# Level products of a blocked triangular inverse on two 64x64 quadrants of TensorE

## The diff under test

`Mn` and `Tm` become stacked like `Sm` and `X`, 128 x 4 x 64, without zero blocks. Each level product becomes two calls, rows 0 to 63 to output partitions 0 to 63, and rows 64 to 127 to output partitions 64 to 127: 64x64 stationary matrices on two diagonal quadrants of the array. ScalarE's copies write a half of the rows instead of a diagonal block, GpSimd's `first_t` works on 256 instead of 512 columns with a PAIR constant made for the stacked form and the stacked identity, and `take_over` clears only `Sb`.

```diff
-    out[PAIR] = -1.0 * ((r // 2 == c // 2) & (r > c))
+    out[PAIR] = -1.0 * ((r % CH // 2 == c % CH // 2) & (r % CH > c % CH))
...
-        k_nat, kn, kb, kbg, kg, vb, U, Mn, Tm, Sb = (nat(n) for n in (
-            "k_nat", "kn", "kb", "kbg", "kg", "vb", "U", "Mn", "Tm", "Sb"))
+        k_nat, kn, kb, kbg, kg, vb, U, Sb = (nat(n) for n in (
+            "k_nat", "kn", "kb", "kbg", "kg", "vb", "U", "Sb"))
...
-        ET, ES, MT, Sm, X = (nat(n, CH) for n in ("ET", "ES", "MT", "Sm", "X"))
+        ET, ES, MT, Sm, X, Mn, Tm = (nat(n, CH) for n in ("ET", "ES", "MT", "Sm", "X", "Mn", "Tm"))
...
-                    ins = act.copy(diag(Mn, c), tiles(LEV)[0:CH, :, c * CH:(c + 1) * CH])
+                    ins = act.copy(Mn[c * CH:(c + 1) * CH, :, :], tiles(LEV)[0:CH, :, c * CH:(c + 1) * CH])
...
-                        ins = act.copy(diag(Tm, c), tiles(NAT)[0:CH, :, c * CH:(c + 1) * CH])
+                        ins = act.copy(Tm[c * CH:(c + 1) * CH, :, :], tiles(NAT)[0:CH, :, c * CH:(c + 1) * CH])
...
-                link(pool.tensor_tensor(Tm[:, :, :], Mn[:, :, :], const(PAIR), mul))
-                pool.tensor_tensor(Tm[:, :, :], Tm[:, :, :], const(IDENT), ALU.add).then_inc(s["tm0"], 1)
+                link(pool.tensor_tensor(Tm[:, :, :], Mn[:, :, :], const(PAIR, 0, CH), mul))
+                pool.tensor_tensor(Tm[:, :, :], Tm[:, :, :], const(STACK_B, CH, CH), ALU.add).then_inc(s["tm0"], 1)
...
-                for b in (Mn, Tm, Sb):
-                    ins = pool.memset(b[:, :, :], 0.0)
-                ins.then_inc(s["zeroed"], 1)
+                pool.memset(Sb[:, :, :], 0.0).then_inc(s["zeroed"], 1)
...
-                        ins = mm(ps[:, LEV, t * CH:(t + 1) * CH], Mn[:, t, :], Sm[:, t, :], start=True, stop=True)
+                        for c in range(2):
+                            r = slice(c * CH, (c + 1) * CH)
+                            ins = mm(ps[r, LEV, t * CH:(t + 1) * CH], Mn[r, t, :], Sm[r, t, :], start=True, stop=True)
...
-                        ins = mm(ps[:, LEV, (T + t) * CH:(T + t + 1) * CH], Tm[:, t, :], X[:, t, :], start=True, stop=True)
+                        for c in range(2):
+                            r = slice(c * CH, (c + 1) * CH)
+                            ins = mm(ps[r, LEV, (T + t) * CH:(T + t + 1) * CH], Tm[r, t, :], X[r, t, :], start=True, stop=True)
```

## What the kernel has to compute

```python
m = jnp.where(strict, jnp.einsum('nbhid,nbhjd->nbhij', kb, k) * dmat, 0.0)
t_inv = lax.linalg.triangular_solve(m + eye, jnp.broadcast_to(eye, m.shape), left_side=True, lower=True)
u = jnp.einsum('nbhij,nbhjd->nbhid', t_inv, v * beta[..., None])
w = jnp.einsum('nbhij,nbhjd->nbhid', t_inv, kb * jnp.exp(G)[..., None])
```

## The kernel as it stood

| | |
|---|---|
| Median of 3 runs | 1157.45 us (1155.19 to 1160.23) |
| Profiled execution, own time | 1164.28 us |
| Its span, slowest core (core 0) | 1162.5 us |
| Spans of the other cores | 1144.2 to 1157.6 us |
| TensorE busy, share of the span | 1022.6 us, 88% |
| GpSimd, VectorE, ScalarE busy | 617.6, 540.1, 511.8 us |
| Mean granted TensorE clock, core 0 | 0.953 |

### Profiler output for the unedited kernel

The page is one execution under the profiler, slowest core; times in us unless marked ns, Lnnn a source line. Parts: engine busy times, 40 slices in busy tenths (PEclk is TensorE's granted clock), DMA queues, the critical chain, the costliest instruction groups (busy, mean ns, idle before and its releaser), DMA issues.

```text
span 1162.5 us, 14689 instructions; the slowest of 8 cores (1144.2 to 1162.5 us)
## 1 busy us (share of the span) xinstructions
PE 1022.6 (88%) x5112; PEld 772.4 (66%) x5112; DVE 540.1 (46%) x927; ACT 511.8 (44%) x1112; POOL 617.6 (53%) x553
## 2 busy tenths in 40 slices
PE   2777669899999999999999999999689998798876
PEld 0221236787878878787878877787457876576654
DVE  1013265545446364554436366335434345338966
ACT  1231124445454544445454556344244443346654
POOL 2002254757657575756657588467646566533222
PEclk9898779899999999999999999999889998899999
DMA  9899914535445555545455458577567666368996
GB/s 254 284 297 293 274 55 112 159 106 135 124 126 139 129 132 135 139 115 132 126 134 140 130 155 213 157 185 195 130 162 216 175 186 187 108 163 258 265 289 198
DMA packets 137597, 200.83 MB, mean 173 GB/s; under 512 B 11293, under 2 KB 63766, under 8 KB 136884
## 3 DMA queue, kind: packets, MB, share of 16 engines
q1 hardware_dynamic: 129024, 184.59, 57.1%
q10 hardware_dynamic: 8052, 14.66, 4.7%
q0 software_dynamic: 448, 0.65, 0.4%
HBM read 197.20 MB, written 2.66 MB: 172 GB/s over the span
## 4 chain that ended last, share of the span: by engine, by line
PE 65%; DMA 14%; DVE 8%; POOL 5%; issue 3%; ACT 2%; SPq 1%; ACTq 0%; POOLq 0%; DVEq 0%
PE ps L1820 26%; PE ps L1845 15%; DMA wide_raw<-in_ada_w 8%; PE ps L1495 4%; PE ps L1559 3%; PE ps L1571 3%; PE ps L1804 3%; POOL wlo L506 3%; DMA raw<-in_w_out 2%; PE ps L1632 2%; DVE cacc L932 2%; PE ps L1814 1%; PE ps L1618 1%; PE ps L1840 1%; DVE wlo L506 1%
## 5 line engine op out<-in xcount | busy, mean ns | idle before, releaser
L506 POOL TENSOR_TENSOR wlo<-raw,whi 128x512 fp32r<-128x512 f32 x250 | 343.6, 1388 | 250.5 <-ACT whi L499 250.1
L1820 PE MATMUL ps<-whi,H 128*128 128x512 f32 x892 | 330.1, 419 | 35.1 <-POOL wlo L506 24.6
L499 ACT ACTIVATE whi<-raw 128x512 fp32r<-128x512 f32 x404 | 243.4, 630 | 191.9 <-PE ps L1820 112.3
L1820 PEld LDWEIGHTS ps<-whi,H 128*128 128x128 f32 x892 | 174.2, 195 | 83.9 <-POOL wlo L506 29.2
L506 DVE TENSOR_TENSOR wlo<-raw,whi 128x512 fp32r<-128x512 f32 x154 | 143.8, 939 | 177.5 <-ACT whi L499 177.0
L1820 PE MATMUL ps<-wlo,H 128*128 128x512 f32 x446 | 180.1, 404 | 0.0
L506 POOL TENSOR_TENSOR Ol<-raw,Oh 128x512 fp32r<-128x512 f32 x69 | 92.4, 1348 | 51.7 <-ACT Oh L499 51.6
L1845 PE MATMUL ps<-H,whi 128*128 128x512 f32 x352 | 118.1, 417 | 0.0
L1804 PE MATMUL ps<-wide_raw,cz 128*32 128x512 f32 x256 | 71.3, 781 | 45.2 <-DMA wide_raw<-in_ada_w 43.6
L1820 PEld LDWEIGHTS ps<-wlo,H 128*128 128x128 f32 x446 | 87.3, 196 | 14.0 <-issue 0.7
L1463 POOL TENSOR_TENSOR H<-xT,H 128x512 fp32r<-128x512 f32 x16 | 23.1, 1458 | 122.6 <-ACT H L820 122.6
(11 more groups left out here) (306 smaller groups left out, 1744.3 us busy)
## 6 DMA issues: line engine op xcount, KB each, us to landing
raw<-in_w_in SPq DMA_DIRECT2D x384, 256.0 KB, 3.3
wide_raw<-in_ada_w SPq DMA_DIRECT2D x64, 512.0 KB, 10.0
raw<-in_ada_w SPq DMA_DIRECT2D x64, 256.0 KB, 3.6
raw<-in_w_out SPq DMA_DIRECT2D x40, 256.0 KB, 7.3
raw<-in_w_proj_a SPq DMA_DIRECT2D x24, 256.0 KB, 3.3
raw<-in_w_proj_b SPq DMA_DIRECT2D x20, 256.0 KB, 5.7
sig<-in_x ACTq DMA_DIRECT2D x4, 1024.0 KB, 12.0
gA<-in_w_out SPq DMA_DIRECT2D x12, 256.0 KB, 7.2
```

Source lines behind the costliest of these rows:

```text
L499: act.activation(by_block(part(n, 0)), by_block(landing(n)), ACT.Copy).then_inc(s["hi"], 1)
L506: eng.tensor_tensor(by_block(part(n, 1)), by_block(landing(n)), by_block(part(n, 0)).bitcast(F32), ALU.subtract).then_inc(s[sem], 1)
L1820: ins = mm(out, x, part(n, low), start=first and m == 0, stop=final and m == 2)
```

## Timing with the edit

The edit hardly moved the run time (-0.42%).

The changed kernel takes 1153.38 us in the median of 20 runs (1146.65 to 1165.58), the kernel before 1158.01 in 20. The ratio is 0.9958, 95% interval 0.9939 to 0.9977: 4.9 us less, between 2.7 and 7.1. (In some runs the cores of one die show a lower granted clock, 0.935 to 0.948 in the one of 1165.58 us, and such runs are left out of all ratios.) The gain is inside the range, on the side that was forecast, and smaller than the 8 us of the forecast. It lies just within the 0.5% that was called no change, to which the prediction gave a chance of 0.22, against 0.56 for more. Spans differ by ten microseconds and more between cores and executions, so I don't read the gain from them but from the stage of the heads.

A forecast was written before the change was run, and what follows sets the result against it. TensorE's instruction stream was taken to bound the heads' stage. 80 groups at 0.90 - 0.80 = 0.10 us each save 8 us, other edits 0, so the median of 1157.45 us becomes 1149.5 us; range 1143 to 1168.

The forecast's parts named there:

- The bound: Heads' stage: TensorE's instruction stream, busy 482.2 of 490 us, is the bound; time taken from it moves everything behind.
- The group of before: Level products before the change: eight passes bound by weight loads, 0.90 us a group, 72 us in all.
- The change of shape: TensorE around each group: drains and loads in the open when switching to 64x64 tiles and back, 0.33 us a group.
- The slot: Level products after: both quadrants in parallel, each of eight pass slots takes a load of 64 columns, 0.056 us.
- GpSimd, 0: First Tm on GpSimd: halved operations free 1.4 us a head, 11 us in all, but gain 0, at best 1 us.
- What is late next: Behind shortened groups: VectorE's Sm and X get 0.1 us less cover; TensorE's list shows one such wait.
- rival 3: Gain made and given back, through VectorE's steps between x and y or the tail's DMA; 1157 us, chance 0.04.
- New waits for Sm or X: TensorE's wait list: such waits appearing there would be a sign that the forecast is wrong; no size given.
- Rival 1: Level products: the quadrants take turns, slot 0.112 us again plus shape change; 26 us more, 1184 us, chance 0.17.
- Rival 2: Level products: quadrants overlap in part, by TensorE's instruction pace; slots 0.065 to 0.085 us, middle 1157 us, chance 0.14.

The follow-up runs named there:

- shape_change: Kernel before with one 64x64 product on quadrant (0,0) ahead of each of its 80 groups; head 69.94 us against 65.65, one run 1189.70 us.
- pool_work: Changed kernel with GpSimd's first product of first_t done three times; head 65.41 us against 64.96, ratio to the kernel before 0.9986.
- pool_match: Changed kernel with one more unread 128x512 GpSimd product ahead of first_t's two; head 65.15 us against 64.96, ratio to the kernel before 0.9977.
- sub1_before: Kernel before with VectorE's subtraction of level 1 one place earlier (59, not 60); head 65.46 us against 65.65, ratio to the kernel before 0.9979.
- sub1_early: Changed kernel with VectorE's subtraction of level 1 one place earlier (59, not 60); head 64.60 us against 64.96, ratio to the kernel before 0.9911.
- one_quadrant: Changed kernel with only the calls for rows 0 to 63, result not the reference's; head 64.90 us against 64.96, one run 1162.65 us.
- same_quadrant: Changed kernel with both calls of a pair on quadrant (0,0), result not the reference's; head 69.17 us against 64.96, one run 1185.01 us.
- quadrant_outer: Changed kernel with loops swapped, four calls on quadrant (0,0) first, then four on (64,64); head 67.39 us against 64.96, one run 1169.45 us.

## Afterwards

### Why the prediction was right, and where it was off

- **The bound.** TensorE's stream is the bound of the heads' stage: 0.69 us a head less there, and the ratio of the whole says the same (0.48% from the heads, 0.42% measured). No loss in the stages behind can be told from the scatter of the runs. Right.
- **The group of before, 0.90 us.** 0.894 by the starts of the records. Right. (the earlier trace rows have 2.10 us for nine big matmuls, not 2.08; it is 0.23 each either way.)
- **The change of shape, 0.33 us.** Read from L1631 and L1632, it came back in the changed kernel and in shape_change (0.45 for it and two slots). Right.
- **The slot.** 0.056 us and "a little bubble"; measured 0.0585. The group is 0.811 us, not 0.80, the gain 0.083 and not 0.10: 6.7 us for 80 groups instead of 8. So the group of before was put 0.006 us too long and that of after 0.011 too short; on a difference of 0.08 that is a fifth. Taken place by place the ten groups save 0.86 us a head, 6.9 us for the 80.
- **GpSimd, 0.** 0.02 us a head at most. But the time freed is 1.1 us a head and not 1.4, and "no wait of TensorE names it" hid that y0's first load already stood waiting for Tm, with the big matmul ahead as its only cover; pool_work and pool_match show it.
- **What is late next.** This is the step that missed: that Sm and X get less cover was seen and priced at nothing, since the earlier trace rows showed one wait for Sm. The same view has a second one, in the last head, `PE ps L1495 <- DVE Sm L981: 0.9, 1, 0.9`. And the weight loads' list had one in each of six heads, 1.4 us in all; that wait grew from 0.16 to 0.33 us a head (sub1_before, sub1_early). It is rival 3 in small: 1.2 of the 6.9 us. 6.9 - 1.2 is 5.7 us, beside the 5.5 by the head's length and inside the interval of 2.7 to 7.1. X got less cover too, and that cost nothing to be seen. "New waits for Sm or X" on TensorE's list were one of the forecast's own signs of being wrong, and those for Sm came.
- **The rivals.** Rival 1 is excluded by the starts of the loads and by one_quadrant; same_quadrant gives its price, 4.2 us a head. Rival 2 is excluded for alternating calls: one_quadrant needs as long for half of the records, and 16 matmul records take 0.61 us, under 40 ns each. (Its sum was a little off: by its own terms slots of 0.065 to 0.085 us are 3 us less to 10 us more.) The Trainium skill ("TensorE: Matmul & The Clock Gate", Wait — 56ns, not 53.3ns?) gives 62 ns of sequencer time for one MATMUL without hardware decoding. Sixteen times that, as the prediction took it, does not fit into 0.61 us; once for each of the eight calls it would fit (0.50 us), so no run here excludes it by the call. In quadrant_outer a part of rival 2 is real, by the order of the calls.

### What to carry to other kernels

Small products whose block-diagonal operand is half zeros can go onto diagonal quadrants, which run fully side by side if their calls alternate; but a change of tile shape in a stream of full-array work costs 0.33 us. A pass of a full-size product took 0.112 us here and its slot on the quadrants 0.0585, so by an estimate from these two a group needs seven passes to pay for the change of shape, and these groups have eight. When TensorE gets faster by a tenth of a microsecond at many places, look for every step of another engine that is ready less than that ahead, in the starts of the records and in the list of the weight loads' waits too, and move those steps along with the change.

### What the hardware did that I had not expected

Two 64x64 tiles on different rows and columns wrote different partitions of one PSUM bank within the same time, with no loss: 0.61 us for one tile's eight passes and for both tiles' sixteen. And TensorE reaches past calls that wait for their quadrant, but only so far: with four calls for one quadrant ahead, the first load of the other quadrant came five slots of 0.0585 us, 0.29 us, late, and yet ahead of the last passes of those four calls.
